# The first gate and up product, interleaved k-tile by k-tile with the arrival of x

## What was changed

Unit 0 and unit 1 are computed together: TensorE transposes two k-tiles, then does all products of these two k-tiles for both units, then transposes the next two. The banks of the transposes are 4 to 7, used twice. The first four units' weights are loaded by eight half-unit transfers (k-tiles 0 to 3, 4 to 7) that SyncE issues without a wait, right after the first norm's gains, and each half is split by itself. The first norm's statistic no longer comes from `xT`: ScalarE squares `xload` (tokens on the partitions) with a sum along the row, takes the root of 128x4, VectorE inverts that and writes four diagonal matrices, and a matmul with ones turns them into the `rstd` row, behind unit 2. GpSimd has no sums in the first norm. The other semaphore counts are shifted to match (`sums_before`).

```diff
         def _(sp):
             def fetch(m, i, src, blocks=UB, width=P):
 
-                if isinstance(i, int) and m + RING * i == 1:
-                    sp.wait_ge(x_landed[-2], 16)
-                if not (isinstance(i, int) and m + RING * i < RING):
-                    sp.wait_ge(w_hi, i * RING + (m - RING + 1))
-                    sp.wait_ge(w_lo, i * RING + (m - RING + 1))
+                sp.wait_ge(w_hi, i * RING + (m - RING + 1))
+                sp.wait_ge(w_lo, i * RING + (m - RING + 1))
                 dst = raw[:, slot(m), 0:blocks, :]
                 if width != P:
                     dst = raw[:, slot(m), :, :].rearrange("p (g c) n -> p g (c n)", c=width // P)
...
 
             rows = ((t["ffn1_norm"], R_N1), (t["mix_norm"], R_MIX), (t["ffn2_norm"], R_N2),
                     (t["ssd_norm"], R_SSDN), (t["pool_scale"], R_PS), (t["conv_b"], R_CB))
-            for a, r in rows:
+            def row(a, r, landing):
                 v = a[0].rearrange("(k p) -> k p", p=P)
-                sp.dma_start(prow[r:r + v.shape[0], :], v).then_inc(par_landed if r else norm_landed, 16)
+                sp.dma_start(prow[r:r + v.shape[0], :], v).then_inc(landing, 16)
+
+            row(*rows[0], norm_landed)
+            for pair in (0, 2):
+                for lo in (0, UB // 2):
+                    ks = slice(lo, lo + UB // 2)
+                    for m in (pair, pair + 1):
+                        w = (wg, wu)[m % 2][0]
+                        landing = half_landed[m] if lo == 0 else landed[m]
+                        sp.dma_start(raw[:, m, ks, :], w[:, ks, block(m // 2)]).then_inc(landing, 16)
+            for a, r in rows[1:]:
+                row(a, r, par_landed)
             sp.dma_start(prow[R_CW:R_CW + TAPS * CT, :],
                          t["conv_w"][0].rearrange("w (k p) -> (w k) p", p=P)).then_inc(par_landed, 16)
-            sp.wait_ge(x_landed[0], 16)
             ffn_fetch(0, M_FFN1)
             sp.dma_start(dt_bias[:, :], t["dt_bias"][0].rearrange("(h a) -> h a", a=1)).then_inc(alog_landed, 16)
             sp.dma_start(a_exp[:, :], t["a_log"][0].partition_broadcast(P)).then_inc(alog_landed, 16)
...
 
             def sum_squares(p, adds=DK):
 
-                if p:
-                    pool.wait_ge(rstd_ready, p)
+                pool.wait_ge(rstd_ready, p)
                 pool.memset(sumsq[:, :], 0.0).then_inc(sum_own, 1)
 
                 def add(d, e):
-                    pool.wait_ge(sq_ready, d + (DK * p + 1))
-                    pool.wait_ge(sum_own, d + ((DK + 1) * p + 1))
+                    pool.wait_ge(sq_ready, d + (DK * (p - 1) + 1))
+                    pool.wait_ge(sum_own, d + (sums_before(p) + 1))
                     pool.tensor_tensor(sumsq[:, :], sumsq[:, :], sq[:, e, :], ALU.add).then_inc(sum_own, 1)
 
                 with pool.Fori(0, adds // 2) as i:
...
             act.activation(par[:, 0:DK], PB[7][:, 0:DK], ACT.Copy).then_inc(par_ready, 1)
             act.wait_ge(consts, 4)
             act.wait_ge(par_ready, 1)
-            for i in range(DK // 2):
-                for d in (2 * i, 2 * i + 1):
-                    norm_hi(0, d, R_N1)
-                if i % 2:
-                    convert(i // 2)
-                for d in ((0, 1), (), (2, 3), (4, 5))[i]:
-                    square(0, d, d % 2, xT[:, cols(d)])
-            convert(2)
-            for d in (6, 7):
-                square(0, d, d % 2, xT[:, cols(d)])
-
+            def first_hi_half(m, h):
+
+                act.wait_ge((half_landed, landed)[h][m], 16)
+                ks = slice(h * (UB // 2), (h + 1) * (UB // 2))
+                act.activation(whi[:, m, ks], raw[:, m, ks], ACT.Copy).then_inc((first_hi, w_hi)[h], 1)
+
+            def tile_hi(d):
+                norm_hi(0, d, R_N1)
+
+            for d in (0, 1):
+                tile_hi(d)
+            for m in (0, 1):
+                first_hi_half(m, 0)
+            for d in (2, 3):
+                tile_hi(d)
+            for m in (0, 1):
+                first_hi_half(m, 1)
+            for d in (4, 5, 6, 7):
+                tile_hi(d)
+            for m in (2, 3):
+                for h in range(2):
+                    first_hi_half(m, h)
+            for c in range(NC):
+                act.activation(in_sq_out[:, c, :], xload[:, c, :], ACT.Square,
+                               accum_out=in_rms[:, 0, c:c + 1]).then_inc(in_sq, 1)
+            act.wait_ge(in_sq, NC)
+            act.activation(in_rms[:, 0, :], in_rms[:, 0, :], ACT.Sqrt, bias=eps[:, 0:1],
+                           scale=1.0 / D).then_inc(std_ready, 1)
             act.wait_ge(par_T, 2)
             act.activation(par[:, DK:], PB[7][:, DK:R_ALL], ACT.Copy).then_inc(par_ready, 1)
-            for m in range(3, RING + 1):
+            for m in (RING, RING + 1):
                 convert(m)
-            convert(RING + 1)
-            rms(0)
             gate_up(0, M_FFN1, 0, split=2)
             with act.Fori(1, FT // 2) as i:
                 gate_up(0, M_FFN1, i)
...
                     if j >= split:
                         convert(m0 + j + RING, i)
 
-            def move(*tiles):
-                for d in tiles:
-                    dve.wait_ge(x_in, d + 1)
-                    dve.tensor_copy(xT[:, cols(d)], PB[d][:, :]).then_inc(x_ready, 1)
-
-            for pair in ((0, 1), (2, 3)):
-                move(*pair)
+            def move(d):
+                dve.wait_ge(x_in, d + 1)
+                dve.tensor_copy(xT[:, cols(d)], PB[4 + d % 4][:, :]).then_inc(x_ready, 1)
+
+            def first_lo_half(m, h):
+
+                dve.wait_ge((first_hi, w_hi)[h], m + 1)
+                ks = slice(h * (UB // 2), (h + 1) * (UB // 2))
+                dve.tensor_tensor(wlo[:, m, ks], raw[:, m, ks], whi[:, m, ks].bitcast(F32),
+                                  ALU.subtract).then_inc((first_lo, w_lo)[h], 1)
+
+            for d in (0, 1):
+                move(d)
+            for d in (0, 1):
+                norm_lo(0, d, R_N1)
+            for m in (0, 1):
+                first_lo_half(m, 0)
+            for d in (2, 3):
+                move(d)
+            for d in (2, 3):
+                norm_lo(0, d, R_N1)
+            for m in (0, 1):
+                first_lo_half(m, 1)
+            for pair in ((4, 5), (6, 7)):
+                for d in pair:
+                    move(d)
                 for d in pair:
                     norm_lo(0, d, R_N1)
-            move(4, 5)
-            convert(0)
-            move(6, 7)
-            for d in range(4, DK):
-                norm_lo(0, d, R_N1)
-            for m in range(1, RING + 2):
+            for m in (2, 3):
+                for h in range(2):
+                    first_lo_half(m, h)
+            dve.wait_ge(std_ready, 1)
+            dve.reciprocal(in_rms[:, 1, :], in_rms[:, 0, :]).then_inc(in_inv, 1)
+            dve.wait_ge(in_inv, 1)
+            for c in range(NC):
+                dve.tensor_scalar(in_diag[:, block(c)], ident[:, :], in_rms[:, 1, c:c + 1], None,
+                                  ALU.mult).then_inc(in_diags, 1)
+            dve.wait_ge(stat_ready, 1)
+            dve.tensor_copy(rstd[:, :], PB[6][:, :]).then_inc(rstd_ready, 1)
+            dve.wait_ge(rstd_ready, 1)
+            for m in (RING, RING + 1):
                 convert(m)
-            inverse(0)
             gate_up(0, M_FFN1, 0, split=2)
             with dve.Fori(1, FT // 2) as i:
                 gate_up(0, M_FFN1, i)
...
                     if not first:
 
                         pe.wait_ge((g_scaled, act_ready)[j % 2], i * 2 + (FT * f + j // 2 - 1))
-                    if first and m0 + j < 2:
-                        continue
                     products(PB[j][:, :], m0 + j, i, UB, xghi, xglo, 0,
                              ready=(xg_lo, DK * 2 * f) if first and j == 0 else None)
-                    if first and j == (2, 0)[f]:
+                    if first and j == 0:
                         stat(2 * f)
 
             def down(f, m0, i, behind=None, tiles=2):
...
             def x_tile(d):
 
                 pe.wait_ge(x_landed[d // 2], 16)
-                if d == DK - 1:
+                if d == 3:
                     pe.wait_ge(par_ready, 1)
+                if d >= 4:
+                    pe.wait_ge(x_ready, d - 3)
                 for c in range(NC):
-                    mm = pe.transpose(PB[d][:, block(c)], xload[:, c, block(d)], ident[:, :])
+                    mm = pe.transpose(PB[4 + d % 4][:, block(c)], xload[:, c, block(d)], ident[:, :])
                 mm.then_inc(x_in, 1)
 
-            def gate(m, k, w, x, **flags):
-
-                return pe.matmul(PB[m][:, :], w[:, m, k, :], x[:, cols(k)], **flags)
-
-            def high(k):
-                pe.wait_ge(xg_hi, k + 1)
-                gate(0, k, whi, xghi, start=k == 0, stop=False)
-
-            def low(k):
-                pe.wait_ge(xg_lo, k + 1)
-                gate(0, k, wlo, xghi, start=False, stop=False)
```

(89 more changed lines are left out.)

## The program it belongs to

```python
def rms_norm(x, g):
    xf = x.astype(jnp.float32)
    y = xf * lax.rsqrt(jnp.mean(xf * xf, axis=-1, keepdims=True) + NORM_EPS)
    return (y * g.astype(jnp.float32)).astype(x.dtype)

def swiglu(h, w_gate, w_up, w_down):
    return (jax.nn.silu(h @ w_gate) * (h @ w_up)) @ w_down
...
        x = x + 0.5 * swiglu(rms_norm(x, ffn1_norm[i]), ffn1_w_gate[i], ffn1_w_up[i], ffn1_w_down[i])
...
```

## Baseline

| quantity | value |
|---|---|
| median of three runs | 1049.3 us |
| span of the profiled execution | 1047.5 us |
| PE busy | 1031.0 us, 98% |
| DVE (VectorE) busy | 566.0 us, 54% |
| ACT (ScalarE) busy | 381.3 us, 36% |
| POOL (GpSimd) busy | 189.4 us, 18% |
| granted PE clock | full in every slice |
| chain that ended last | PE 97%, DVE 1% |
| PE busy in 0 to 14, 14 to 20, 20 to 26, 26 to 32 us | 6.59, 4.60, 4.54, 6.00 us |
| DMA rate in 0 to 14 us | 268 GB/s |
| L452 ACT, one unit to its high part | 1052 ns mean |
| ACT table load ahead of the root (at 29.75 us) | 1.28 us |
| L680 DVE reciprocal of 128x512 | 3.35 us |

### One profiled run, no edit

One profiled execution on the slowest core, in us unless ns is written; L12 is line 12 of the kernel. 1 busy time (PEld: TensorE's weight loads), 2 busy tenths in 40 slices (PEclk: granted clock), 3 DMA queues, 4 the chain that ended last, 5 costly groups with the idle time before them and its releaser, 6 DMA issues.

```text
span 1047.5 us, 13549 instructions
## 1 busy us (share of the span) xinstructions
PE 1031.0 (98%) x4780; PEld 842.7 (80%) x4780; DVE 566.0 (54%) x677; ACT 381.3 (36%) x485; POOL 189.4 (18%) x169
## 2 busy tenths in 40 slices
PE   6999999999999999999999999999999999999997
PEld 4888888888888878877777888888888888888887
DVE  7554444444344458776789885554444444444432
ACT  6333332233333346653233753333322333232332
POOL 5011011011000032321053361210110101101100
PEclk9999999999999999999999999999999999999999
DMA  6443333322333443322222233333332333233322
GB/s 184 119 124 97 100 100 98 90 83 68 99 96 95 116 115 92 96 64 79 81 74 68 63 99 112 90 99 100 100 97 88 96 100 90 68 109 93 95 68 81
DMA packets 188809, 99.08 MB, mean 95 GB/s; under 512 B 3716, under 2 KB 188136, under 8 KB 188776
## 3 DMA queue, kind: packets, MB, share of 16 engines
q1 hardware_dynamic: 186520, 96.03, 31.6%
q10 hardware_dynamic: 2256, 2.62, 0.8%
HBM read 96.54 MB, written 2.10 MB: 94 GB/s over the span
## 4 chain that ended last, share of the span: by engine, by line
PE 97%; DVE 1%; DMA 0%; ACT 0%; issue 0%
PE bank L1042 30%; PE bank L1043 30%; PE bank L1044 30%; DVE xglo L674 1%; PE bank L1194 1%; PE bank L1181 1%; PE bank L1097 1%; PE bank L1338 1%; PE bank L1340 1%; PE bank L1339 1%; PE bank L1199 1%; PE bank L1162 0%; PE bank L1172 0%; PE bank L1273 0%; DMA xload<-in_x 0%; DVE xT L702 0%
## 5 line engine op out<-in xcount | busy, mean ns | idle before, releaser
L1042 PE MATMUL bank<-xghi,w_hi_part 128*128 128x512 f32 (+1 forms) x984 | 388.1, 394 | 0.0
L1043 PE MATMUL bank<-xglo,w_hi_part 128*128 128x512 f32 (+1 forms) x984 | 383.2, 389 | 0.0
L1044 PE MATMUL bank<-xghi,w_lo_part 128*128 128x512 f32 (+1 forms) x984 | 383.1, 389 | 0.0
L669 DVE TENSOR_TENSOR w_lo_part<-w_raw,w_hi_part 128x1024 fp32r<-128x1024 f32 x199 | 260.3, 1309 | 190.3 <-ACT w_hi_part L452 185.1
L452 ACT ACTIVATE w_hi_part<-w_raw 128x1024 fp32r<-128x1024 f32 x199 | 209.1, 1052 | 207.9 <-PE bank L1044 203.3
L1042 PEld LDWEIGHTS bank<-xghi,w_hi_part 128*128 128x128 f32 (+1 forms) x984 | 183.9, 187 | 43.6 <-issue 4.8
L1043 PEld LDWEIGHTS bank<-xglo,w_hi_part 128*128 128x128 f32 (+1 forms) x984 | 184.0, 187 | 39.7 <-issue 1.4
L1044 PEld LDWEIGHTS bank<-xghi,w_lo_part 128*128 128x128 f32 (+1 forms) x984 | 183.9, 187 | 39.3
L367 POOL TENSOR_TENSOR gate_buf<-gate_buf,rstd 128x512 f32<-128x512 f32 x44 | 56.9, 1293 | 407.2 <-ACT gate_buf L477 407.2
L1042 PE MATMUL bank<-acthi,w_hi_part 128*128 128x512 f32 x330 | 129.0, 391 | 0.0
L1044 PE MATMUL bank<-acthi,w_lo_part 128*128 128x512 f32 x330 | 128.5, 389 | 0.0
(11 more groups left out here) (197 smaller groups left out, 751.4 us busy)
## 6 DMA issues: line engine op xcount, KB each, us to landing
w_raw<-in_ffn_w_gate SPq DMA_DIRECT2D x44, 512.0 KB, 3.8
w_raw<-in_ffn_w_up SPq DMA_DIRECT2D x44, 512.0 KB, 3.8
w_raw<-in_w_in SPq DMA_DIRECT2D x29, 512.0 KB, 3.8
w_raw<-in_ffn_w_down SPq DMA_DIRECT2D x32, 384.0 KB, 3.2
w_raw<-in_ffn_w_down SPq DMA_DIRECT2D x32, 320.0 KB, 3.0
w_raw<-in_w_out SPq DMA_DIRECT2D x16, 512.0 KB, 3.6
xload<-in_x ACTq DMA_DIRECT2D x4, 512.0 KB, 5.9
out<-xtok SPq DMA_DIRECT2D x4, 512.0 KB, 3.1
```

What stands on the lines that cost most here:

```text
L669: dve.tensor_tensor(wlo[:, slot(m)], raw[:, slot(m)], whi[:, slot(m)].bitcast(F32), ALU.subtract).then_inc(w_lo, 1)
L1042: pe.matmul(bank, w, h, start=first and n == 0, stop=False)
L1043: pe.matmul(bank, w, l, start=False, stop=False)
L1044: mm = pe.matmul(bank, wl, h, start=False, stop=last and n == blocks - 1)
```

## Timing with the edit

The edit hardly moved the run time (+0.42%).

The changed kernel takes 1053.4 us (median of four runs, 1052.52 to 1056.0), against 1049.4 us before (four runs, 1049.17 to 1050.95). The ratio is 1.0042 with a 95% interval of 1.003 to 1.0053: slower by 4 us. The prediction had 1050.6 us and a range up to 1052.8.

The account below looks back on a forecast made before the run. TensorE, busy for 98% of the span, was taken to bound the kernel. Unit 2 would start at 29.2 us against 28.42 and the diagonals come about 0.5 us late: total +1.3 us, giving 1050.6 us, range 1047.8 to 1052.8.

Parts of the forecast that it names:

- the closed loop: First two units: each pair's transposes wait behind the previous pair's products; about 5.5 us per pair, about 1.9 idle on TensorE.
- the start of x: Kernel start: first x at 4.68 us, moved to about 5.3 by 256 KB of weights beside it.
- the sum: Start of unit 2: first x, a 7 us loop, three of 5.5 to 5.6, parameter transpose; 29.2 us against 28.42.
- slow transposes: First loop: cold transposes, 3.27 us for sixteen, counted within its 7 us.
- the parameter transpose: Term before unit 2 starts: 0.25 us added for this transpose.
- the new statistic's own step: Behind unit 2: ScalarE's half conversions, squares and table load make the diagonals come about 0.5 us after unit 2 ends.
- TensorE's waits for low parts: Kernel before, ahead of unit 2: waits of 2.9 us in all go away, but are already inside the 28.42 us.
- The other way: Loops overlap more, TensorE idle only 1 us per pair: unit 2 near 26, 1046.5 us; chance of faster 0.13.
- Its fear that weights beside x would delay the first pair: Kernel start: 256 KB of weights beside x move first x from 4.68 to about 5.3 us.

## Review

### Why the prediction was wrong

**The main cause.** The new order makes TensorE transpose a pair of k-tiles only when all products of the pair before are issued, so that every pair's copy, high part and low part are waited for, 5.8 us per pair where TensorE has 3.6 us of work. With the transposes one pair ahead and everything else of the change kept, the kernel took 1044.0 us instead of 1053.4, and unit 2 started at 22.8 us instead of 32.3. The slower result is this order, together with the slow stretches of TensorE that its idle time brings.

| kernel | unit 2 starts, us | median, us |
|---|---|---|
| before | 28.42 | 1049.2 to 1049.4 |
| statistic from the tokens alone | 24.05 | 1045.9 |
| the same, with eight unread additions on GpSimd | 27.57 | 1049.2 |
| whole change, idle time filled in all four loops | 28.90 | 1050.6 |
| whole change, idle time filled in loops 2 to 4 | 30.89 | 1052.8 |
| whole change | 32.31 | 1053.4 |
| whole change, transposes one pair ahead | 22.77 | 1044.0 |

**Right: the closed loop.** The prediction read four loops from the program's order, 7 us for the first and 5.5 to 5.6 for the others, where TensorE needs only 3.6. With four extra matmuls behind each pair's transposes, which fill idle time and whose results nobody reads, all products go at full pace: the loops take 6.9 and 5.8 us, and unit 2 starts at 28.90 (predicted 29.2). That this kernel takes 1050.6 us, the very time predicted, is in part luck: the start of x was put 0.6 us too late and each later loop 0.2 too short. The 0.2 is in part a slip in the count: behind a pair's last low part nine products are left, not eight, and 3.6 us and nine products of 0.227 make 5.6 us, eight make 5.4. With the transposes one pair ahead a loop takes 3.6 us.

**Wrong: the pace of TensorE in those loops.** The step that failed is the size of the loops in the sum, of the first above all, worked out from products at 0.227 us. The sum allowed for slow transposes, not for slow products. In the first loop of the changed kernel TensorE had been idle for 2.06 us behind eight transposes, and most of the twelve products went 0.43 us apart. The first loop took 8.7 us, not 7. In the third the granted clock fell to 0.50, 1.2 GHz, after two loops with idle stretches, products went 0.43 us apart once more, and the loop took 7.3 us, not 5.6. Together with 0.4 us in the other two, less 0.8 that the start of x and the parameter transpose were put too high, that is 3.1 us: 29.2 becomes 32.3.

Extra matmuls in the idle time of all loops removed both, and gave 2.8 us back (1050.6); without those in the first loop it was 0.6 (1052.8). So the slow first loop is worth about 2.2 us in the medians (1052.8 less 1050.6), of which 1.7 is seen in the loop itself (8.6 against 6.9 us). The dropped clock cost 1.5 us in the profiled run; the 0.6 us between the medians lies within the spread of the runs, so what it costs in the median is not shown. Without the drop, the slow first loop alone puts the time at 1052.8 us, the upper edge of the range.

The Trainium skill, page "TensorE: Matmul & The Clock Gate", section "What's actually happening", says that a gate sets the array's clock by how busy TensorE has been lately, with 1.2 GHz when it has been idle. Section "Back-to-back issue gap" of that page of the Trainium skill gives N ÷ 1.2 GHz between starts for the slow array, by which an estimate for 512 columns is 427 ns. The spacing of 0.43 us agrees with it in both loops, in the third with a granted clock of 0.50 beside it, in the first with one of 1.00.

**Right: the new statistic's own step.** The diagonals were put at 0.5 us behind the end of unit 2. The statistic's matmul started 5.94 us behind the start of unit 2 instead of 5.44, which is the 0.5 us, and unit 3 came 0.6 us later behind unit 2 than before (6.50 against 5.89).

**Not seen: what the statistic gives.** The prediction named TensorE's waits for low parts in the kernel before as 2.9 us, already inside the old start of unit 2, and counted nothing more for them. Its loops did use the short low parts of 0.76 us, so the sum is not wrong by it, but it hid how far the two halves pull apart. In the old order, with only the statistic changed, unit 2 starts 4.4 us sooner, and the kernel took 1045.9 us. With eight additions that nobody needs back on GpSimd it took 1049.2 us, as before. The interleave in this order, with its half-unit weight transfers, thus loses about 7.5 us (1053.4 less 1045.9), not 4. With the transposes one pair ahead it gains 1.9 (1045.9 less 1044.0), a difference of medians whose runs nearly touch (1045.45 to 1046.62 against 1043.73 to 1045.47). The Trainium skill, page "SBUF — State Buffer", section "Who interferes with whom", says that a VectorE instruction with two inputs in SBUF contends with a GpSimd instruction that reads SBUF. This case agrees: the low part, with two tensors from SBUF, went from 0.75 us in the median to 1.34 and 1.38 beside additions, while the copies from a bank took 0.67 to 0.69 us in the kernel before, beside additions or not:

```profile
L702 DVE COPY xT<-bank x8: 674/678/692, 5.8 to 15.5; 128x512 f32<-128x512 f32 x8
```

**The other way, and the transfers.** The prediction gave 1046.5 us if the loops overlapped more. They did not: 5.8 us a loop with 3.6 us of work leaves 2.2 us of TensorE's time unused, not 1. Its fear that weights beside x would delay the first pair, to 5.3 us, did not come true: the first transposes started at 4.75 us, before at 4.68. The transfers of x took longer to land (7.3 us in the median, before 5.9), but in this order TensorE waited for none but the first.

### What to carry to other kernels

An engine that runs in order must have the producer's step for the next piece ahead of the consumer's step for this one; interleave finely, but one stage ahead. Count a loop twice, by its work and by the full chain through the other engines, and where the chain is longer, price TensorE's work at both of its speeds. Before moving sums to GpSimd "for free", look at how long VectorE's instructions with two inputs from SBUF take while GpSimd runs.

### What the runs showed of the hardware

- Eight additions of 128x512 on GpSimd, read by nobody, cost the kernel with the statistic from the tokens 3.3 us (1045.9 to 1049.2), through low parts on VectorE that took 1.38 us in the median instead of 0.75.
- Extra matmuls made a kernel faster: 1050.6 us with them, 1053.4 without.
- In the first loop of the changed kernel the profile shows a granted clock of 1.00 while products go 0.43 us apart, the same pace as where it shows 0.50. So here the spacing of starts, and not the clock row, told the speed at the start of the kernel.
